# HGRN2 decay sums in a two-layer decoder step: one scan per head replaced by two half-length scans outward from the chunk middles, the key's factor folded into tanh and an exponential's bias, a new issue order for layer 1

## The chip, the cores and the metric

The program runs on all 8 cores of one Trainium2 chip. Each core takes one prompt of 2048 tokens and 16 of the 128 sample tokens; the cores exchange nothing. The metric is the device time of the slowest core in microseconds (us).

## The reference

Only layer 1 changes (HGRN2, 16 heads with 128 key and 128 value channels, chunks in the reference of 64 tokens). For each head:

```python
g = jnp.logaddexp(jnp.log(lb), jnp.log1p(-lb) + jax.nn.log_sigmoid(fx))   # log of the forget gate f
k = (1.0 - lb) * jax.nn.sigmoid(-fx)                                      # = 1 - f
bcum = cumsum(g)                            # inside a chunk
o_inter = (q * exp(bcum)) @ S               # q is scaled by 128 ** -0.5
a[t, s] = sum_k q[t,k] * k[s,k] * exp(bcum[t,k] - bcum[s,k])   # s <= t
S_new = exp(b_last) * S + (k * exp(b_last - bcum)).T @ v
o = rmsnorm_per_head(o_inter + a @ v) * c_norm_w * silu(gate)
```

The 128 sample tokens take one step of the same recurrence, each with its own state S.

## The kernel before

The prompt is worked off in two passes of 1024 tokens (`ps` 0 and 1; `TH` is 1024). A pass runs layer 0, a seam, layer 1 (`layer_c` on every engine) and a seam. The sample tokens' HGRN2 step lies in layer 1 of pass 1 (tiles `hs_*`, columns `TH:TH+NS`), and the state update of layer 0 for the samples (Mamba-2, 32 units, tiles `s_*`) in layer 1 of pass 0, on GpSimd and on SyncE's DMA queue.

In `layer_c` the 1024 tokens of a head are 8 chunks of 128. Channels lie on the partitions, time on the free axis. The stages of a head h, with the names that the code, the order tables and this text use:

- `g`, `f`, `q`: TensorE projects gate, forget input and query into PSUM (L739, 16 matmuls of 512 columns each); `v0`, `v1` (L1206) project the values of a pair of heads. ScalarE takes them out: Silu into `c_sgate` (L1639), Tanh of half the forget input into `c_sg` (L1648), a cast into `c_q` (L1677), a copy into `vtm` (L1685).
- `ln`: `c_g` = Ln(scale * tanh + bias) (L1670), the log of the forget gate.
- `B`: one VectorE scan sums `c_g` over the whole 1024 tokens into `c_B` (L2193).
- `gm`: the sums at the chunks' middles are copied to `c_mid` (L2200, L2201) and subtracted from every token's sum (L2202), so that exponents stay small to both sides of a middle. `sc` (L2208) is the difference of neighbouring middles, `sce` (L1697) its exponential.
- `k`: VectorE turns the tanh in `c_sg` into 1 - f (L2187).
- `e1`, `em`: ScalarE takes exp(+) into `c_B` (L1700) and exp(-) into `c_g` (L1703).
- `q`, `kt` on VectorE: `c_q` = `c_q` * QSCALE * `c_B` (L2221) and `c_kt` = `c_sg` * `c_g` (L2228).
- TensorE: `A` (L1235) key times query, `kt` (L1225) key transposes, `kv` (L1245) key times value, `o` (L1255, L1256) the output, `hn` (L1264) the sum of squares over channels. ScalarE's `kt` (L1709) copies the transposes, `o` (L1735) squares the output, `hn` (L1741, L1750) makes the root. VectorE's `A` (L2234) masks, `kv` (L2254, eight steps) and `S` (L2260, L2262, L2265) carry the state, `og` (L2271) and `fin` (L2288) finish the head.
- Samples of pass 1: `fs` (projections), `hk` (TensorE L1277, VectorE L2215), `hkv` (TensorE L1286, two groups of 8; VectorE L2242), `hd` (ScalarE L1715, decay of 8 of the 16 states), `hl` (GpSimd L2369, the other 8), `hc` (L1719), `ho`, `hns`. The states of all 16 samples of a head lie in one buffer, `hs_S`; SyncE stores it and loads the next head's.
- Units of pass 0: `su` is GpSimd's part (L2347, L2349, L2352, L2356), `sr` VectorE's reduction (L2156). `s_S` has two buffers. GpSimd's last operation of a unit waits for the reduction of the unit before. At every fourth unit SyncE first waits for the unit before, and then loads `s_Bb` and `s_Cb` ahead of `s_S`.
- `op`: eight blocks of the output projection (L909) for the first eight heads, inside the heads from the ninth on.

Every engine works its own list in order. `head_order` makes it: each stage has a number per engine and pass (`HEAD0`, `HEAD1` and so on), a stage of head h gets h plus that number, and the list is sorted by it. Numbers of different engines aren't on one clock: only the order inside an engine counts. PSUM is taken in pairs of banks, handed out in turn: `P` has two pairs for all projections and the samples' small products, so a projection waits until the one two before it has been taken out.

## Time and profile before

| | |
|---|---|
| median of 3 runs | 1985.23 us (1977.31 to 1989.73) |
| profiled execution, its own time | 1983.48 us |
| its span on the slowest core (core 0) | 1982.1 us |
| spans of the other cores | 1960.5 to 1980.7 us |
| layer 1 of pass 0, in the trace | about 481 to 886 us |
| layer 1 of pass 1 | about 1405 to 1875 us |
| granted TensorE clock, mean | 0.912 |

All durations below are from core 0 of this one execution. In a row of busy times by stretch the columns are the stretch, its length, the busy times of PE (TensorE), PEld (its weight loads), DVE (VectorE), ACT (ScalarE) and POOL (GpSimd), the granted clock, the DMA engines' share and GB/s. In a row of waits the engine and operation that waited stand left of the arrow, what it waited for right of it, then the sum in us, the number of times and the longest. In a row of a group: line, engine, operation, output and inputs, form and count, then busy us and mean ns of one, then the idle time just before them.

### The profile page before, as it was taken

What the parts mean: (1) busy time and instruction counts of PE and PEld (TensorE: products, weight loads), DVE (VectorE), ACT (ScalarE), POOL (GpSimd) and SP (SyncE); (2) the same over time, 40 slices, a digit from 0 to 9 for tenths busy, and PEclk for the clock granted to TensorE, in tenths of its full rate; (3) what the DMA queues carried; (4) which work ended last, traced back from release to release, by engine and by line L of the source; (5) the groups of instructions that cost most, each with busy time, mean ns of one, the idle gap of its engine ahead of it and who ended that gap; (6) DMA issues with size and microseconds to landing.
All of it is one profiled execution on the core that took longest, in us unless ns stands there. A gap on an engine that the chain in (4) does not pass through costs nothing.

```text
span 1982.1 us, 31535 instructions; the slowest of 8 cores (1960.5 to 1982.1 us)
## 1 busy us (share of the span) xinstructions
PE 1570.0 (79%) x10475; PEld 860.2 (43%) x10650; DVE 1319.0 (67%) x2000; ACT 1160.2 (59%) x1682; POOL 320.4 (16%) x265
## 2 busy tenths in 40 slices
PE   4899776776877798869689986677788788987587
PEld 4344343333544454444434433333455454554344
DVE  3566599743887866974545569964587776787645
ACT  3688456632765645653458855653476775577323
POOL 1000000000565554600000000000111101111000
PEclk9899887896999899879989998789998989998698
DMA  9032620245676576535602361033566556656422
GB/s 193 12 49 38 96 44 1 33 53 64 103 107 107 97 127 98 110 72 131 149 1 31 55 117 22 1 56 52 64 129 128 118 128 107 112 124 139 96 38 87
DMA packets 230866, 162.92 MB, mean 82 GB/s; under 512 B 8547, under 2 KB 222863, under 8 KB 230646
## 3 DMA queue, kind: packets, MB, share of 16 engines
q0 software_dynamic: 114448, 80.26, 30.9%
q1 hardware_dynamic: 116262, 80.66, 15.3%
q8 instruction: 89, 1.46, 0.3%
q14 instruction: 67, 0.55, 0.1%
HBM read 205.65 MB, written 35.82 MB: 122 GB/s over the span
## 4 chain that ended last, share of the span: by engine, by line
PE 47%; DVE 18%; issue 14%; ACT 8%; DMA 8%; POOL 4%; DVEq 1%; SPq 0%; ACTq 0%; another core or an unknown queue 0%; POOLq 0%
PE pb L739 16%; PE pb L1034 5%; PE pb L1077 5%; PE pb L909 5%; DMA s_S<-sbs 4%; PE pb L1206 3%; DMA wb<-ab_w_out 2%; PE pb L853 2%; DVE c_U L2254 2%; DVE c_B L2193 2%; PE pb L879 1%; ACT sq L1348 1%; PE pb L728 1%; DVE xnT L1820 1%; DMA bss<-s_S 1%
## 5 line engine op out<-in xcount | busy, mean ns | idle before, releaser
L739 PE MATMUL pb<-xnT,wb 128*128 128x512 bf16 x2364 | 563.9, 393 | 11.9 <-DVE hs_lm L2215 3.1
L739 PEld LDWEIGHTS pb<-xnT,wb 128*128 128x128 bf16 x2432 | 240.4, 101 | 304.1 <-issue 52.1
L1034 PE MATMUL pb<-mixT,wb 128*128 128x512 bf16 x499 | 125.2, 409 | 16.3 <-DVE mixT L2288 8.1
L909 PE MATMUL pb<-mixT,wb 128*128 128x512 bf16 x499 | 116.7, 390 | 19.3 <-DMA wb<-ab_w_out 13.4
L1206 PE MATMUL pb<-wb,xnT 128*128 128x256 bf16 x1024 | 124.7, 283 | 2.0 <-ACT rstd L1373 2.0
L1077 PE MATMUL pb<-xnT,wb 128*128 128x512 bf16 x499 | 123.5, 389 | 2.6 <-DVE hT L1971 1.6
L2336 POOL DMA_DIRECT2D wb<-c_w_in x64 | 57.8, 908 | 389.8 <-PE pb L728 185.6
L1206 PEld LDWEIGHTS pb<-wb,xnT 128*128 128x128 bf16 x1024 | 103.7, 102 | 22.5 <-issue 2.1
L2077 DVE TENSOR_TENSOR plesg<-plesg,pb 128x512 f32<-128x512 f32 x64 | 44.0, 687 | 91.5 <-ACT plesg L1601 86.8
L1601 ACT ACTIVATE plesg<-pb 128x512 f32<-128x512 f32 x64 | 38.1, 597 | 103.5 <-PE pb L1077 99.7
L2254 DVE SCALAR_TENSOR_TENSOR c_U<-c_U,c_sce,pb 128x128 f32<-128x128 f32 x224 | 77.7, 347 | 23.3
L1971 DVE TENSOR_TENSOR hT<-hT,pb 128x1024 f32<-128x1024 f32 x32 | 39.0, 1219 | 80.0 <-PE pb L1034 80.0
L2193 DVE TENSOR_TENSOR_SCAN c_B<-onesF,c_g 128x1024 f32<-128x1024 f32 x32 | 74.7, 2335 | 26.3 <-ACT c_g L1670 26.3
L1571 ACT CAST xnT<-hT 128x1024 bf16<-128x1024 f32 x32 | 33.4, 1045 | 98.1 <-DVE hT L1971 98.1
L1034 PEld LDWEIGHTS pb<-mixT,wb 128*128 128x128 bf16 x512 | 52.3, 104 | 84.9 <-issue 36.6
L909 PEld LDWEIGHTS pb<-mixT,wb 128*128 128x128 bf16 x512 | 50.1, 100 | 80.5 <-issue 27.3
L2336 POOL DMA_DIRECT2D wb<-ab_w_in x18 | 15.8, 886 | 414.5 <-PE pb L728 229.9
L1735 ACT ACTIVATE c_osq<-pb 128x1024 bf16<-128x1024 f32 x32 | 32.8, 1024 | 73.5 <-PE pb L1256 73.4
L1077 PEld LDWEIGHTS pb<-xnT,wb 128*128 128x128 bf16 x512 | 50.1, 99 | 58.4 <-issue 7.6
L1954 DVE TENSOR_TENSOR hT<-hT,pb 128x1024 f32<-128x1024 f32 x32 | 38.9, 1217 | 52.8 <-PE pb L909 52.8
L1685 ACT CAST vtm<-pb 128x1024 bf16<-128x1024 f32 x32 | 32.3, 1008 | 66.0 <-PE pb L1206 66.0
L981 PE MATMUL pb<-wb,xnT 128*128 128x512 bf16 x248 | 64.4, 414 | 7.1 <-DVE hT L1971 3.8
(338 smaller groups left out, 3500.3 us busy)
## 6 DMA issues: line engine op xcount, KB each, us to landing
wb<-c_w_in POOLq DMA_DIRECT2D x64, 512.0 KB, 10.4
wb<-ab_w_in POOLq DMA_DIRECT2D x18, 1024.0 KB, 12.6
hs_S<-sc SPq DMA_DIRECT2D x32, 512.0 KB, 5.8
cs<-hs_S SPq DMA_DIRECT2D x32, 512.0 KB, 3.8
xin<-xp SPq DMA_DIRECT2D x4, 2048.0 KB, 14.5
wb<-ab_w_out POOLq DMA_DIRECT2D x8, 1024.0 KB, 14.7
wb<-ple_gate POOLq DMA_DIRECT2D x8, 1024.0 KB, 9.4
s_S<-sbs SPq DMA_DIRECT2D x32, 256.0 KB, 4.6
```

The lines of the kernel that those rows point to most:

```text
L739: i = T.matmul(pb[:, 512 * u:512 * u + 512], lhsT=wt[:, kc, fcol:fcol + 128], rhs=xnT[:, kc, 512 * u:512 * u + 512], start=kc == 0, stop=k ...
L853: i = T.matmul(pb[:, t0:t0 + 512], lhsT=dgB[s][:, kk, :], rhs=bx[s][:, t0 + kk:t0 + kk + 512], start=kk == 0, stop=kk == 3)
L909: i = T.matmul(pb[:, t0:t0 + 512], lhsT=w[:, k, (c % 4) * 128:(c % 4) * 128 + 128], rhs=mixT[:, slots[k], t0:t0 + 512], start=k == 0, stop ...
L981: i = T.matmul(pb[:, 512 * gg:512 * gg + 512], lhsT=xnT[:, kc, cs], rhs=wz[:, kc, :], start=kc == 0, stop=kc == 7)
L1034: i = T.matmul(pb[:, 512 * c:512 * c + 512], lhsT=w[:, k, f0:f0 + 128], rhs=mixT[:, slot(k), 512 * u:512 * u + 512], start=k == 0, stop=k ...
L1077: i = T.matmul(pb, lhsT=weight(key)[:, kc, (c % 4) * 128:(c % 4 + 1) * 128], rhs=xnT[:, kc, 512 * u:512 * u + 512], start=kc == 0, stop=kc ...
L1206: i = T.matmul(pb[:, j * 256:(j + 1) * 256], lhsT=xnT[:, kc, t0:t0 + 128], rhs=wv[:, kc, :], start=kc == 0, stop=kc == 7)
L1971: V.tensor_tensor(out=h2, in0=h2, in1=pb.rearrange("p (c t) -> p c t", t=512), op=ALU.add).then_inc(*d_out.up(name, ps, 1, c2, u))
L2077: V.tensor_tensor(out=plesg[c % 2][:], in0=plesg[c % 2][:], in1=pb, op=ALU.mult).then_inc(*d_ple.up(ps, layer, u, c, 0))
L2193: V.tensor_tensor_scan(out=c_B[s][:], data0=onesF[:, 0:1].to_broadcast([128, TH]), data1=c_g[s][:, 0:TH], initial=0.0, op0=ALU.mult, op1=A ...
L2254: V.scalar_tensor_tensor(out=c_U[:, j, :], in0=c_U[:, j - 1, :] if j else Sc[:, h, :], scalar=c_sce[s][:, j:j + 1], in1=pb[:, j * 128:(j + ...
L2336: G.dma_start(out=weight(key), in_=src).then_inc(*w_in[PLACES[done][0]].up(key))
```

## The change

1. The decay sums are made outward from each chunk's middle. `zone` is a mask of ones with a zero at the start of every 64. Two scans of 512 elements, with `zone` as the multiplier, restart at every half chunk: one runs backward over all first halves and subtracts, one forward over all second halves and adds. For this ScalarE's `ln` writes `c_g` with all first halves in front and all second halves behind (`by_half`). `gm`, `c_mid` and the whole-tile subtraction are gone; two small memsets are added.
2. `k` is gone for the prompt: the tanh changes its sign, `em` gets ln((1-lb)/2) as bias (computed once at the start), and the key product becomes (tanh + 1) * `c_g`. For the 16 sample columns `k` stays.
3. QSCALE moves from the query product to ScalarE's copy of the query.
4. `em` is made before `e1`; `c_sgate` has two buffers and no longer three.
5. The tables of `head_order` have new numbers for both passes.

```diff
 HEAD0 = {
-    "pe": {"f": 0.0601, "g": 0.1265, "q": 0.573, "A": 1.1439, "kt": 1.1901, "kv": 1.4094, "o": 1.974, "hn": 2.0235},
...
+    "pe": {"g": -0.2376, "f": -0.1473, "q": 0.156, "kt": 0.8608, "A": 0.8688, "kv": 1.1081, "o": 1.6273, "hn": 1.779},
...
+        zone = r.take("zone", [128, 8, 64])
...
+                act.wait_ge(*d_dv.at("half"))
+                A.activation(out=dv[:, 64:80], in_=dv[:, 32:48], func=AF.Ln).then_inc(*a_dv.up("lnk"))
...
-                        if h > 2:
-                            act.wait_ge(*d_f1.at("s" if ps else ps, h - 3))
+                        if h > 1:
+                            act.wait_ge(*d_f1.at("s" if ps else ps, h - 2))
...
-                        A.activation(out=c_sg[s][:, 0:TH], in_=pb, func=AF.Tanh, scale=0.5).then_inc(*a_f.up(ps, h))
+                        A.activation(out=c_sg[s][:, 0:TH], in_=pb, func=AF.Tanh, scale=-0.5).then_inc(*a_f.up(ps, h))
...
-                        A.activation(out=c_g[s][:, 0:n], in_=c_sg[s][:, 0:n], func=AF.Ln, scale=dv[:, 32 + h:33 + h], bias=dv[:, 16 + h:17 + h]).then_inc(
+                        A.activation(out=by_half(c_g[s][:, 0:TH]), in_=in_time(c_sg[s][:, 0:TH]), func=AF.Ln, scale=dv[:, 48 + h:49 + h], bias=dv[:, 16 + h:17 + h]).then_inc(
...
-                        A.copy(out=c_q[s][:], in_=pb).then_inc(*a_q.up(ps, h))
+                        A.mul(out=c_q[s][:], in_=pb, mul=QSCALE).then_inc(*a_q.up(ps, h))
...
+                        A.activation(out=in_time(c_g[s][:, 0:TH]), in_=by_half(c_B[s][:, 8:]), func=AF.Exp, scale=-1.0, bias=dv[:, 64 + h:65 + h]).then_inc(*a_em.up(ps, h))
...
-                        V.tensor_tensor_scan(out=c_B[s][:], data0=onesF[:, 0:1].to_broadcast([128, TH]), data1=c_g[s][:, 0:TH], initial=0.0, op0=ALU.mult,
+                        V.memset(c_B[s][:, 519:520], 0.0).then_inc(*d_B.up(ps, h, 0))
+                        V.tensor_tensor_scan(out=c_B[s][:, 518:6:-1], data0=zone[:].rearrange("p j t -> p (j t)"), data1=c_g[s][:, 511::-1], initial=0.0,
+                                             op0=ALU.mult, op1=ALU.subtract).then_inc(*d_B.up(ps, h, 1))
+                        V.tensor_tensor_scan(out=c_B[s][:, 520:1032], data0=zone[:].rearrange("p j t -> p (j t)"), data1=c_g[s][:, 512:TH], initial=0.0,
+                                             op0=ALU.mult, op1=ALU.add).then_inc(*d_B.up(ps, h))
...
-                        V.tensor_tensor(out=c_g[s][:, 0:TH].rearrange("p (j t) -> p j t", t=128), in0=B3, in1=B3[:, :, 63:64].to_broadcast([128, NCH, 128]),
...
+                        V.tensor_tensor(out=c_sc[s][:], in0=c_B[s][:, 519:1032:64], in1=c_B[s][:, 7:520:64], op=ALU.subtract).then_inc(*d_sc.up(ps, h))
+                        dve.wait_ge(*d_sc.at(ps, h))
+                        V.memset(c_B[s][:, 71:456:64], 0.0).then_inc(*d_g.up(ps, h))
...
-                        V.scalar_tensor_tensor(out=c_q[s][:], in0=c_q[s][:], scalar=QSCALE, in1=c_B[s][:], op0=ALU.mult, op1=ALU.mult).then_inc(*d_q.up(ps, h))
+                        V.tensor_tensor(out=in_time(c_q[s][:]), in0=in_time(c_q[s][:]), in1=by_half(c_B[s][:, 8:]), op=ALU.mult).then_inc(*d_q.up(ps, h))
...
-                        V.tensor_tensor(out=c_kt[s][:], in0=c_sg[s][:, 0:TH], in1=c_g[s][:, 0:TH], op=ALU.mult).then_inc(*d_kt.up(ps, h))
+                        V.scalar_tensor_tensor(out=c_kt[s][:], in0=c_sg[s][:, 0:TH], scalar=1.0, in1=c_g[s][:, 0:TH], op0=ALU.add, op1=ALU.mult).then_inc(*d_kt.up(ps, h))
```

What the new tables move is seen in the engines' lists. The first place is TensorE in pass 0, from the end of one head's `o` to the next head's `kv` and what follows, before (`c_osq` is read by `hn`, `c_kt` with `identB` by `kt`, with `c_q` by `A`, `c_ktm` by `kv`, `xnT,wb` is a projection):

```order
L1256 MATMUL pb<-c_q_149,c_Sbf 128x128
L1264 MATMUL pb<-c_osq,onesB 128x512 x2
L739 MATMUL pb<-xnT,wb 128x512 x32
L1235 MATMUL pb<-c_q_159,c_kt_160 128x128 x8
L1225 MATMUL pb<-identB,c_kt_160 128x128 x8
L1245 MATMUL pb<-vtm_146,c_ktm 128x128 x8
L1206 MATMUL pb<-wb,xnT 128x256 x32
```

The same place on TensorE after the change, where the code's lines are 8 further on:

```order
L1264 MATMUL pb<-c_q_149,c_Sbf 128x128
L747 MATMUL pb<-xnT,wb 128x512 x16
L1272 MATMUL pb<-c_osq,onesB 128x512 x2
L747 MATMUL pb<-xnT,wb 128x512 x16
L1233 MATMUL pb<-identB,c_kt_159 128x128 x8
L1243 MATMUL pb<-c_q_158,c_kt_159 128x128 x8
L1253 MATMUL pb<-vtm_146,c_ktm 128x128 x8
```

One of the two projections (it is `g`) moved between `o` and `hn`, and `kt` moved ahead of `A`.

The second place is ScalarE in pass 1, before, from the copy of the values to the decay of the sample states (`c_osq` is the square `o`, `c_B` is `e1`, `c_g` is `em`, `c_rs` is `hn`, `hs_S` is `hd`):

```order
L1685 CAST vtm_146<-pb 128x1024
L1735 ACTIVATE c_osq<-pb 128x1024
L1700 ACTIVATE c_B_148<-c_g_145 128x1024
L1703 ACTIVATE c_g_145<-c_g_145 128x1024
L1741 ACTIVATE c_rs<-pb 128x1024
L1746 ACTIVATE c_rs<-pb 128x16
L1750 ACTIVATE c_rs<-c_rs 128x1040
L1697 ACTIVATE c_sce_153<-c_sc_152 128x9
L1639 ACTIVATE c_sgate_166<-pb 128x1024
L1715 ACTIVATE hs_S<-hs_S,hs_eg_176 128x128 x8
```

The same place on ScalarE after:

```order
L1714 ACTIVATE c_g_145<-c_B_148,dv 128x1024
L1710 ACTIVATE c_sce_152<-c_sc_151 128x9
L1698 CAST vtm_146<-pb 128x1024
L1717 ACTIVATE c_B_148<-c_B_148 128x1024
L1749 ACTIVATE c_osq<-pb 128x1024
L1729 ACTIVATE hs_S<-hs_S,hs_eg_174 128x128 x8
L1755 ACTIVATE c_rs<-pb 128x1024
L1760 ACTIVATE c_rs<-pb 128x16
L1764 ACTIVATE c_rs<-c_rs 128x1040
L1649 ACTIVATE c_sgate_163<-pb 128x1024
```

Both exponentials now stand ahead of the square, and the decay of the sample states ahead of `hn` and Silu.

The third place is VectorE in pass 1, before, between two chains of the state (`c_U` is `kv`, `c_Sbf` and `Sc` are `S`):

```order
L2254 SCALAR_TENSOR_TENSOR c_U<-c_U,c_sce_163,pb 128x128 x7
L2260 TENSOR_SCALAR c_Sbf<-Sc,c_sce_163 128x128
L2262 TENSOR_TENSOR c_Sbf<-c_U,c_sce_163 128x896
L2265 TENSOR_SCALAR Sc<-c_U,c_sce_163 128x128
L2193 SCALAR_TENSOR_TENSOR c_B_148<-onesF,c_g_145 128x1024
L2187 TENSOR_SCALAR c_sg_144<-c_sg_144,dv 128x1040
L2200 COPY c_mid_151<-c_B_148 128x8
L2201 COPY c_mid_151<-c_B_148 128x1
L2202 TENSOR_TENSOR c_g_145<-c_B_148 128x1024
```

The same place on VectorE after:

```order
L2264 SCALAR_TENSOR_TENSOR c_U<-c_U,c_sce_161,pb 128x128 x7
L2208 MEMSET c_B_148 128x1
L2209 SCALAR_TENSOR_TENSOR c_B_148<-zone,c_g_145 128x512
L2211 SCALAR_TENSOR_TENSOR c_B_148<-zone,c_g_145 128x512
L2201 TENSOR_SCALAR c_sg_144<-c_sg_144,dv 128x16
L2217 TENSOR_TENSOR c_sc_151<-c_B_148 128x9
L2219 MEMSET c_B_148 128x7
L2270 TENSOR_SCALAR c_Sbf<-Sc,c_sce_161 128x128
L2272 TENSOR_TENSOR c_Sbf<-c_U,c_sce_161 128x896
L2275 TENSOR_SCALAR Sc<-c_U,c_sce_161 128x128
```

The state's end (`S`) now stands behind the next head's scans, `k` and `sc`, and `k` covers 16 columns.

## Rows read from the trace of the kernel before

**Rows 1.** The page: its header and the engines' busy times.
```profile
span 1982.1 us, 31535 instructions; the slowest of 8 cores (1960.5 to 1982.1 us)
...
PE 1570.0 (79%) x10475; PEld 860.2 (43%) x10650; DVE 1319.0 (67%) x2000; ACT 1160.2 (59%) x1682; POOL 320.4 (16%) x265
```

**Rows 2.** Busy times by stretch: layer 1 of pass 0 and of pass 1.
```profile
481.00:886.00 405.00, 324.44 (x2082) 192.57 (x2114) 310.00 (x401) 244.36 (x243) 207.96 (x158) 0.91 0.64 104
1405.00:1875.00 470.00, 379.26 (x3131) 230.44 (x3179) 344.29 (x465) 305.73 (x502) 67.98 (x50) 0.92 0.63 120
```

**Rows 3.** Waits in layer 1 of pass 0.
```profile
POOL s_S L2347 <- DMA s_S<-sbs: 86.2, 11, 14.4
...
POOL s_SC L2356 <- DVE s_yT L2156: 37.8, 11, 7.3
...
PE pb L1235 <- DVE c_kt L2228: 26.9, 8, 7.9
DVE s_yT L2156 <- POOL s_SC L2356: 26.0, 7, 7.6
...
PE pb L1264 <- ACT c_osq L1735: 19.6, 14, 1.6
PE pb L1245 <- ACT c_ktm L1709: 17.0, 13, 1.4
```

**Rows 4.** Waits in layer 1 of pass 1.
```profile
PE pb L1286 <- ACT c_sgate L1639: 23.2, 15, 1.6
...
PE pb L1264 <- ACT c_osq L1735: 20.1, 13, 1.6
...
PE pb L1277 <- DVE c_sg L2187: 15.0, 10, 4.8
```

**Rows 5.** Groups of VectorE by form, layer 1 of pass 0.
```profile
L2193 DVE TENSOR_TENSOR_SCAN c_B<-onesF,c_g 128x1024 f32<-128x1024 f32 x16 | 36.5, 2281 | 16.2 <-ACT c_g L1670 16.2
...
L2202 DVE TENSOR_TENSOR c_g<-c_B 128x1024 f32<-128x1024 f32 x16 | 23.7, 1481 | 0.0
L2187 DVE TENSOR_SCALAR c_sg<-c_sg,dv 128x1024 f32<-128x1024 f32 x16 | 22.2, 1388 | 0.0
```

**Rows 6.** Groups of VectorE by form, layer 1 of pass 1.
```profile
L2202 DVE TENSOR_TENSOR c_g<-c_B 128x1024 f32<-128x1024 f32 x16 | 19.4, 1210 | 0.0
L2187 DVE TENSOR_SCALAR c_sg<-c_sg,dv 128x1040 f32<-128x1040 f32 x16 | 18.8, 1177 | 0.0
```

**Rows 7.** A VectorE group of 512 elements, layer 0 of pass 0 (250 to 480 us).
```profile
L2031 DVE TENSOR_TENSOR ytmp<-Sssm,eall 128x512 f32<-128x512 f32 x15 | 10.3, 684 | 0.0
```

**Rows 8.** Groups of ScalarE by form, layer 1 of pass 0.
```profile
L1648 ACT ACT_TABLE_LOAD x16 | 20.5, 1283 | 6.2 <-PE pb L739 6.0
...
L1670 ACT ACTIVATE c_g<-c_sg,dv 128x1024 f32<-128x1024 f32 x16 | 19.9, 1241 | 0.2
...
L1703 ACT ACTIVATE c_g<-c_g 128x1024 f32<-128x1024 f32 x16 | 16.9, 1057 | 1.5
```

**Rows 9.** DMA issues in pass 0: queue, count, size, median us to landing.
```profile
s_S<-sbs SPq DMA_DIRECT2D x32, 256.0 KB, 4.6
...
s_Bb<-scr_bc SPq DMA_DIRECT2D x8, 256.0 KB, 6.2
```

**Rows 10.** ScalarE in order of time, one head of pass 1: start us, us, operation.
```profile
1761.29 1.05 ACT L1700 ACTIVATE c_B<-c_g 128x1024 f32<-128x1024 f32 x1
...
1770.54 2.43 ACT L1715 ACTIVATE hs_S<-hs_S,hs_eg 128x128 f32<-128x128 f32 x8
```

**Rows 11.** GpSimd and VectorE in order of time in that head.
```profile
1755.91 2.48 POOL L2369 TENSOR_TENSOR hs_S<-hs_S,hs_eg 128x1024 f32<-128x1024 f32 x1 [14.35 <-DMA hs_S<-sc]
...
1756.62 2.33 DVE L2187 TENSOR_SCALAR c_sg<-c_sg,dv 128x1040 f32<-128x1040 f32 x1
```

**Rows 12.** TensorE in order of time in that head: a projection (`f`), 15 of its 16 matmuls recorded.
```profile
1744.95 3.40 PE L739 MATMUL pb<-xnT,wb 128*128 128x512 bf16 x15
```

**Rows 13.** The loads of the sample states `hs_S`, whole program.
```profile
DMA to landing us min/median/max: 4.2/5.8/12.9
```

More of the change, by code:

```diff
@@ L518, in write_program @@
         r = Region(scratch)
-        c_sg, c_g, c_B, c_q, c_sgate, c_kt, c_mid, c_sc, c_sce, vtm, hs_vs = ([] for _ in range(11))
+        c_sg, c_g, c_B, c_q, c_sgate, c_kt, c_sc, c_sce, vtm, hs_vs = ([] for _ in range(10))
         for i in range(2):
@@ L524, in write_program @@
             hs_vs.append(r.take(f"hs_vs{i}", [16, 256], BF16))
-            c_B.append(r.take(f"c_B{i}", [128, TH]))
+            c_B.append(r.take(f"c_B{i}", [128, 8 + TH]))
             c_q.append(r.take(f"c_q{i}", [128, TH], BF16))
             c_kt.append(r.take(f"c_kt{i}", [128, TH], BF16))
-            c_mid.append(r.take(f"c_mid{i}", [128, 10]))
             c_sc.append(r.take(f"c_sc{i}", [128, 9]))
             c_sce.append(r.take(f"c_sce{i}", [128, 9]))
-        for i in range(3):
+        for i in range(2):
             c_sgate.append(r.take(f"c_sgate{i}", [128, NCOL], BF16))
+        zone = r.take("zone", [128, 8, 64])
         c_At = r.take("c_At", [128, NCH, 128], BF16)
@@ L2131, in layer_c @@
                 n = ncols_late(ps)
-                for s in range(2):
-                    V.memset(c_mid[s][:, 0:1], 0.0).then_inc(*d_sc.up(ps, "0", s))
+                V.memset(zone[:], 1.0).then_inc(*d_con.up("one", ps))
+                dve.wait_ge(*d_con.at("one", ps))
+                V.memset(zone[:, :, 0:1], 0.0).then_inc(*d_con.up("zone", ps))
                 if ps == 1:
```

87 lines of the change are left out of this document (39 added, 48 removed), and 17 rows, old and new, of tables (HEAD0, HEAD1).

## The prediction

> **What bounds the kernel now.** I read the page's header first [rows 1]: TensorE is the busiest engine, 1570 of 1982 us, VectorE comes second with 1319 us. No engine is full over the whole span, so the two stretches that the change touches have to be read alone. In the stretch view [rows 2] layer 1 of pass 0 takes 405 us with TensorE busy for 324.4, so 80.6 us of TensorE idle; layer 1 of pass 1 takes 470 us with 379.3 busy, 90.7 idle. VectorE is busy for 310.0 and 344.3. No engine is the bound there: what can be won is TensorE's idle time, 171 us at most, and the view of waits says who makes it.
>
> In pass 0 [rows 3] TensorE waits 19.6 us (14 times, 1.4 us each) for the square between `o` and `hn`, and 17.0 us (13 times, 1.3 us each) for the copy of the transposed keys between `kt` and `kv`: two bubbles in every head that come from the order of TensorE's own list. Another 26.9 us in 8 longer waits, up to 7.9 us, are for `c_kt`. Behind these stands a second chain, the 32 sample units: GpSimd waits 86.2 us for the load of `s_S` and 37.8 us for VectorE's reduction, VectorE 26.0 us for GpSimd. The waits in both directions say that heads and units run at almost the same pace and hold each other up by turns.
>
> In pass 1 [rows 4] the waits are short and regular: 23.2 us of `hkv` for Silu (15 times; the second group needs the pair of banks that Silu empties), 20.1 us between `o` and `hn`, 15.0 us of `hk` for VectorE's `k`.
>
> **VectorE's work.** Per head of pass 0 the change removes L2202 (1.48 us) and L2187 (1.39 us) [rows 5], in pass 1 1.21 and 1.18 us [rows 6]; the two small copies to `c_mid` I leave out. What it adds: a second scan. An operation of 512 elements takes 684 ns [rows 7], one of 1024 takes 1210 [rows 6], so an instruction's fixed part is 2 x 684 - 1210 = 158 ns. The two half scans should cost the old 2.28 us [rows 5] plus 0.16. The two memsets, and in pass 1 the `k` of 16 columns, I take at that fixed part, 0.16 us each. Net: 2.87 - 0.48 = 2.4 us per head in pass 0 (38 us), 2.39 - 0.64 = 1.75 us in pass 1 (28 us), together 66 us less busy time. No row shows a scan that runs backward, or strided halves on ScalarE. Nothing in the trace makes them cheaper; the bound above is that the backward half takes as long as the old whole scan, 1.1 us more per head or 36 us. I take zero, since the multi-dimensional L2202 keeps the pace of a flat operation. The query product swaps one two-input form for another and the key product too; I take both as unchanged.
>
> **ScalarE's work.** In pass 0 the tanh loads its own table once per head [rows 8], because `sce` and the copy stand between it and Silu; with `g` and `f` adjacent that load (1.28 us, 16 times, 20.5 us) goes. The bias of `em` costs about half of what two per-partition operands add to L1670 against L1703, (1241 - 1057) / 2 = 92 ns, 3 us in all. ScalarE is busy for 244 of 405 us, so these are mostly off the path. At the start of the program one more Ln with a table load costs 1 to 2 us.
>
> **Pass 0, what reaches the end.** TensorE's list now has a projection of 3.4 us [rows 12] between `o` and `hn`; the square needs 1.4, so that bubble (19.6 us) goes. `A`, now behind `kt`, covers about 0.45 us of the next one, 13 x 0.45 = 6 us. Together 25 us. But the units don't get faster by it. At each fourth unit SyncE fetches `s_Bb` (6.2 us to landing) and `s_Cb` ahead of `s_S` (4.6) [rows 9], and VectorE, whose list holds the reductions between the heads' work, can't pass by a late one. So about one unit in four is paced by the transfers, and three by the heads: I count three quarters of 25, 19 us, and give 4 back as longer waits of VectorE for GpSimd: **-15 us**. The bounds: 0, if the units set the pace all the time, and -38, if all that GpSimd waits for VectorE goes.
>
> One rule of the chip bears on this. The trace shows L2202 at 1481 ns beside GpSimd's units and 1210 in pass 1 [rows 5, 6], and L2187 at 2.33 us [rows 11] against a mean of 1.18, in a head where GpSimd works on `hs_S` from 1755.9 to 1758.4 us, over the same time. The Trainium skill, "SBUF — State Buffer", section "Who interferes with whom", says why: VectorE's second port is GpSimd's, an operation in a two-port mode locks it whole, and one with two SBUF inputs contends with GpSimd's reads; by this rule each removed instruction also frees GpSimd for its length, and the trace agrees on VectorE's side.
>
> **Pass 1.** The order of TensorE's list stays the same but for `A`, now ahead of `hkv`. It fills 0.45 us of the 1.6 us wait for Silu: 15 x 0.45 = -7. The wait of `hk` goes, since `k` shrinks to 16 columns and the scans no longer stand behind `S`: -15. Against it: `e1` (1.05 us) [rows 10] now stands ahead of the square. In every second head the copy of the values, which waits for TensorE, comes before `e1`, so the square and with it `hn` comes up to 1 us late: 8 x 1 = +8. `S`, now behind scans, `k` and `sc` (about 3 us), must be done when TensorE comes to `o`; between lie a query and a value projection, 7 us, so it costs nothing, unless VectorE is late already. `hd` (2.43 us) [rows 10] moves from behind Silu to ahead of `hn`; TensorE's projection `g` covers about that much: +3. Sum **-11 us**. Two gate buffers: Silu of head h must wait for `og` of head h-2, which stands a few microseconds ahead of it in VectorE's list; no cost, and one if `og` gets late.
>
> **Ends.** At a layer's end nothing covers the last head's chain; it is shorter by one L2202, 1.2 us a pass: **-3 us** for both, **+1** at the start.
>
> **Sum.** -15 - 11 - 3 + 1 = -28 us. Against the profiled execution's own time: 1983.5 - 28 = 1955.5; this execution lies 1.7 us under the median of the runs, so the forecast is **1957 us**, own range 1940 to 1970. About 1% (20 us) is what a measurement of this kernel can tell from no change.
>
> **Rivals.**
> - **The waits only move (0.23).** In pass 0 the units hold the pace all the time; for it speak the 86.2 us of waits for `s_S`, which nothing here shortens. In pass 1 the square and `hd` eat what `hk` and `hkv` give; or the backward scan costs up to its bound. Pass 0 gives 3, pass 1 gives 5: 1985 - 8 = 1977 us.
> - **All of VectorE's time counts (0.19).** If VectorE is what holds heads and units, as the 26.9 and 37.8 us of waits suggest, the 66 us go whole: 1985 - 66 = 1919 us. In sentences of the page only: if GpSimd is freed as the Trainium skill says, the units shrink too, and that is the way to this case. Against it: VectorE is busy for no more than 77% of either stretch.
> - **Slower, by ScalarE in pass 1 (0.11).** `hd` waits for the load of `hs_S`, which takes 5.8 us to landing and up to 12.9 [rows 13], and behind it now stand `hn`, Silu and the key copy, for which TensorE waits. From the moment that `hd` begins after TensorE's `hn` has ended, every head pays: `hd`'s 2.43 us in full, 16 x 2.43 = 39, and the load's lateness on top. Before, Silu stood ahead of it. With -15, -3 and +1 of the rest: 1985 + 39 - 17 = 2007 us, and more if loads are late. Against it: the samples' exponential, a query and a value projection of TensorE and the square all lie between the load's earliest start and `hd`, more than the median load takes.
> - The forecast's own case has 0.48.
>
> **How the numbers follow.** The range that leaves out no more than 2 in 10 reaches from the larger gain to the no-change case with its bound of the scan: 1920 to 1990 us. Faster by over 1% (under 1965): 0.19 and most of the forecast's 0.48, 0.59. Within 1%: 0.23 and the rest of the forecast's case, less what lies near the edge, 0.29. Slower: 0.12.
>
> **What the changed profile would show.** No `c_mid`, no L2202; half scans near 1.2 us each, and the backward one not longer; VectorE's busy time down by about 66 us. In pass 0 no wait of TensorE for `c_osq`, 32 table loads on ScalarE, more wait of VectorE for GpSimd, units ending at nearly the same pace. In pass 1 no wait of `hk` for `c_sg`, `hkv` waiting 1.1 us for Silu, `hn` waiting longer. The prediction is wrong if `hd` shows idle time for a load ahead of it, if `og` holds Silu up, if GpSimd's units get markedly shorter, or if the clock granted in either stretch moves from 0.91 by more than 0.02, which alone is worth 0.02 / 0.91 of 324 or 379 us, 7 to 8 us each.

## The result, and the profile after

The kernel after takes 1974.1 us (median of 20 runs, 1968.2 to 2120.9) against 1983.1 us before (20 runs). The ratio is 0.9961, 95% interval 0.9944 to 0.9979, or 7.7 us less, where 28 were forecast: the direction held, the size did not, and 1957 us was not reached. The ratio leaves out the executions in which a die runs at a lower clock; they reach far above the medians, in one kernel below (`hl_and_v`) more often than not, and there the profiled execution is compared.

The page after: header and busy times (for rows 1).

```profile
span 1979.7 us, 31702 instructions; the slowest of 8 cores (1950.6 to 1979.7 us)
...
PE 1582.5 (80%) x10650; PEld 860.1 (43%) x10650; DVE 1262.5 (64%) x1984; ACT 1150.6 (58%) x1685; POOL 313.9 (16%) x265
```

VectorE has lost 56.5 us of busy time, of the 66 forecast, and TensorE's share has hardly moved. This slowest core is also an outlier of its execution, so a comparison of one core of before with one of after would mislead. The trace holds all eight; from here on a stretch of layer 1 is taken on each core from ScalarE's first Tanh or Silu to the start of the last head's `fin`, and its mean over the eight cores is given. From core to core the stretches have a standard deviation of mostly 2 to 7 us (from the shortest core to the longest up to 23), so a mean is good to about 1 to 2.5.

| mean of 8 cores, us | before | after | difference |
|---|---|---|---|
| start to layer 1 of pass 0 | 487.5 | 488.8 | +1.3 |
| layer 1, pass 0 | 391.2 | 376.4 | -14.8 |
| between | 530.0 | 530.4 | +0.4 |
| layer 1, pass 1 | 449.6 | 451.2 | +1.6 |
| rest | 114.3 | 114.9 | +0.6 |
| span | 1972.6 | 1961.7 | -10.9 |

All of the gain is in pass 0, and it is the 15 us of the forecast. Pass 1, from which 11 were expected, gave nothing. The rows of the two stretches on the slowest core (for rows 2; same columns):

```profile
481.00:876.00 395.00, 323.15 (x2120) 191.07 (x2119) 273.38 (x385) 225.49 (x228) 202.69 (x158) 0.91 0.66 106
1397.00:1872.00 475.00, 384.37 (x3167) 231.49 (x3168) 323.58 (x464) 313.20 (x518) 66.08 (x49) 0.91 0.61 119
```

Waits after, layer 1 of pass 0, slowest core (for rows 3):

```profile
POOL s_S L2357 <- DMA s_S<-sbs: 137.6, 15, 27.5
...
DVE s_yT L2170 <- POOL s_SC L2366: 38.8, 9, 11.8
...
PE pb L1253 <- DVE c_At L2244: 29.2, 13, 4.2
POOL s_SC L2366 <- DVE s_yT L2170: 20.0, 6, 5.0
...
PE pb L1243 <- DVE c_q L2232: 18.8, 7, 9.9
...
PE pb L1272 <- ACT c_osq L1749: 2.5, 2, 1.3
PE pb L1253 <- ACT c_ktm L1723: 2.2, 1, 2.2
```

The two bubbles of rows 3 are gone: `hn` for the square, `kv` for the key copy. In place of the second one `kv` now waits 29.2 us for VectorE's mask (`c_At`). `A`, `kv` and `hn` share one pair of banks (group `A`), and with `A` directly ahead of `kv` the mask has no cover. GpSimd waits longer for `s_S` than before (137.6 us against 86.2 on the slowest cores, 117 against 79 in the mean).

Waits after, layer 1 of pass 1, slowest core (for rows 4):

```profile
ACT c_g L1714 <- DVE c_B L2219: 36.4, 16, 2.8
...
PE pb L1272 <- ACT c_osq L1749: 20.2, 14, 1.7
PE pb L1294 <- ACT c_sgate L1649: 18.6, 14, 2.3
...
PE pb L1285 <- ACT vtm L1698: 11.3, 8, 1.9
...
PE pb L1263 <- DVE Sc L2275: 9.0, 7, 1.7
PE pb L1243 <- ACT c_rs L1760: 8.4, 3, 5.3
```

`hk` no longer waits for VectorE's `k`, but for the copy of the values (L1285 <- L1698). The first row says why that copy is late: ScalarE stands still 36.4 us, in every one of the 16 heads, in front of `em` (L1714), for the scans and what follows them. Before, no such row existed. One head in order of time on each engine (start us, us, operation); first VectorE, then GpSimd:

```profile
1653.82 1.22 DVE L2209 TENSOR_TENSOR_SCAN c_B<-zone,c_g 128x512 f32<-128x512 f32 x1
...
1654.95 2.85 DVE L2211 TENSOR_TENSOR_SCAN c_B<-zone,c_g 128x512 f32<-128x512 f32 x1
1657.73 0.27 DVE L2201 TENSOR_SCALAR c_sg<-c_sg,dv 128x16 f32<-128x16 f32 x1
```

```profile
1654.04 2.69 POOL L2379 TENSOR_TENSOR hs_S<-hs_S,hs_eg 128x1024 f32<-128x1024 f32 x1 [2.18 <-ACT c_osq L1742]
```

And ScalarE:

```profile
1653.61 0.22 ACT L1705 ACTIVATE hs_eg<-c_g 128x16 f32<-128x16 f32 x1
...
1658.39 1.15 ACT L1714 ACTIVATE c_g<-c_B,dv 128x1024 f32<-128x1024 f32 x1 [2.47 <-DVE c_B L2219]
...
1661.84 1.01 ACT L1698 CAST vtm<-pb 128x1024 bf16<-128x1024 f32 x1 [1.15 <-PE pb L1214]
```

`eg` (L1705) stands directly behind `ln` in the new table, and GpSimd's `hl` waits for it in the code (the view names L1742, which ended 0.14 us later on the same engine); `ln` releases the scans. The two start within 0.3 us of each other. The half scan that starts while `hl` runs takes 2.85 us instead of 1.20, and `em` and the copy behind it come that much later. By line (ns: shortest, median, longest, then the starts of the first and the last):

```profile
L2209 DVE TENSOR_TENSOR_SCAN c_B<-zone,c_g x16: 1219/1226/2833, 1415.9 to 1833.2; 128x512 f32<-128x512 f32 x16
```

```profile
L2211 DVE TENSOR_TENSOR_SCAN c_B<-zone,c_g x16: 1192/2852/2855, 1417.1 to 1834.3; 128x512 f32<-128x512 f32 x16
```

On this core 12 of the 16 heads have a stretched half scan (L2211 in 11, L2209 in one). Four have none: in three of them `hl` was released by its load and not by `eg`, in the fourth it ran 1.9 us and was done before the second half scan began. The shortest times, 1.22 and 1.19 us, settle the open price: a backward scan costs 0.03 us more than a forward one.

### The profile page after: what moved, and what is told of

Read it like the earlier page. It is cut to its first block, busy times and chain, and to the rows that moved or that the text cites. A ratio compares the mean times of both kernels' runs of the same rounds, so it can differ in the third digit from the quotient of the medians.

```text
span 1979.7 us, 31702 instructions; the slowest of 8 cores (1950.6 to 1979.7 us)
## 1 busy us (share of the span) xinstructions
PE 1582.5 (80%) x10650; PEld 860.1 (43%) x10650; DVE 1262.5 (64%) x1984; ACT 1150.6 (58%) x1685; POOL 313.9 (16%) x265
## 4 chain that ended last, share of the span: by engine, by line
PE 43%; DVE 18%; issue 15%; DMA 10%; ACT 10%; POOL 3%; DVEq 1%; ACTq 0%; SPq 0%; POOLq 0%
PE pb L747 15%; PE pb L1085 5%; PE pb L1042 5%; PE pb L917 5%; DMA s_S<-sbs 4%; DMA wb<-ab_w_out 2%; DVE c_B L2211 2%; DVE c_U L2264 2%; PE pb L861 2%; PE pb L887 1%; PE pb L1214 1%; ACT sq L1358 1%; DVE xnT L1834 1%; PE pb L736 1%; PE pb L775 1%
## 5 line engine op out<-in xcount | busy, mean ns | idle before, releaser
L747 PE MATMUL pb<-xnT,wb 128*128 128x512 bf16 x2432 | 581.3, 395 | 3.6 <-DVE xnT L1834 1.4
L917 PE MATMUL pb<-mixT,wb 128*128 128x512 bf16 x512 | 118.7, 389 | 18.6 <-DMA wb<-ab_w_out 12.4
L1085 PE MATMUL pb<-xnT,wb 128*128 128x512 bf16 x512 | 123.6, 385 | 1.6 <-DVE hT L1985 1.6
L1985 DVE TENSOR_TENSOR hT<-hT,pb 128x1024 f32<-128x1024 f32 x32 | 39.0, 1219 | 78.3 <-PE pb L1042 78.3
L2252 DVE TENSOR_TENSOR hs_S<-hs_S,pb 128x1024 f32<-128x1024 f32 x32 | 38.9, 1221 | 62.0 <-PE pb L1294 62.0
L1698 ACT CAST vtm<-pb 128x1024 bf16<-128x1024 f32 x32 | 32.1, 1004 | 75.1 <-PE pb L1214 75.1
L775 PE MATMUL pb<-sq,onesB 128*128 128x512 bf16 x64 | 29.0, 461 | 57.8 <-ACT sq L1358 57.7
L2379 POOL TENSOR_TENSOR hs_S<-hs_S,hs_eg 128x1024 f32<-128x1024 f32 x16 | 37.1, 2320 | 238.7 <-ACT c_osq L1742 155.4
L1690 ACT ACTIVATE c_q<-pb 128x1024 bf16<-128x1024 f32 x32 | 32.8, 1023 | 71.7 <-PE pb L747 71.7
```

Source lines behind the costliest of these rows:

```text
L747: i = T.matmul(pb[:, 512 * u:512 * u + 512], lhsT=wt[:, kc, fcol:fcol + 128], rhs=xnT[:, kc, 512 * u:512 * u + 512], start=kc == 0, stop=k ...
L775: T.matmul(pb[:, :], lhsT=onesB[:], rhs=sq[:, c % 4, :], start=c == 0, stop=c == 7).then_inc(*p_nrm.up(ps, w, u, c))
L917: i = T.matmul(pb[:, t0:t0 + 512], lhsT=w[:, k, (c % 4) * 128:(c % 4) * 128 + 128], rhs=mixT[:, slots[k], t0:t0 + 512], start=k == 0, stop ...
L1085: i = T.matmul(pb, lhsT=weight(key)[:, kc, (c % 4) * 128:(c % 4 + 1) * 128], rhs=xnT[:, kc, 512 * u:512 * u + 512], start=kc == 0, stop=kc ...
L1985: V.tensor_tensor(out=h2, in0=h2, in1=pb.rearrange("p (c t) -> p c t", t=512), op=ALU.add).then_inc(*d_out.up(name, ps, 1, c2, u))
```

## The experiments

All are edits of the kernel after, unless said otherwise. The passes are the means defined above, in us; the ratio is to the kernel before, with its interval. There are sixteen of them.

| kernel | ratio | pass 0 | pass 1 |
|---|---|---|---|
| before | 1 | 391.2 | 449.6 |
| after | 0.9961 (0.9944-0.9979) | 376.4 | 451.2 |
| `hl_after_scans` | 0.9875 (0.9855-0.9896) | 373.0 | 433.9 |
| `v_before_em` | 0.9913 (0.9883-0.9944) | 370.9 | 445.5 |
| `hd_behind_silu` | 0.9934 (0.9907-0.9960) | 374.6 | 446.8 |
| `S_before_B` | 1.0094 (1.0067-1.0121) | 372.6 | 480.6 |
| `hl_after_S` | 0.9865 (0.9835-0.9896) | 374.1 | 428.0 |
| `hl_and_v` | profile only, slowest core 1965.7 | 373.0 | 446.9 |
| `old_orders` | 0.9919 (0.9889-0.9949) | 375.8 | 444.0 |
| `g_behind_hn` | 0.9969 (0.9952-0.9986) | 374.9 | 449.4 |
| `no_reload` | 0.9832 (0.9778-0.9887) | 349.0 | 448.1 |
| `pad_before_scans` | 1.0020 (0.9988-1.0051) | 387.4 | 449.7 |
| `pad_behind_fin` | 1.0049 (1.0024-1.0075) | 392.8 | 448.1 |
| `hl_S_hd` | 0.9817 (0.9765-0.9868) | 372.5 | 427.9 |
| `no_reload_g` | 0.9891 (0.9805-0.9976) | 352.2 | 448.9 |
| `before_no_reload` (from before) | 0.9909 (0.9887-0.9930) | 368.6 | 447.2 |
| `early_reload` | 0.9865 (0.9840-0.9890) | 352.6 | 451.1 |
| `all_edits` | 0.9739 (0.9689-0.9789) | 354.1 | 427.7 |

Kernels with pass 0 unchanged read 370.9 to 376.4 there, and with pass 1 unchanged 448.1 to 451.2: differences below 5 us say nothing.

No experiment holds the clock. TensorE has the same matmuls in all of them, but is busy for a longer or shorter time: busy time times granted clock (means) stays at 286 to 293 us in pass 0 and at 337 to 341 in pass 1, while the clock goes from 0.897 to 0.971 and from 0.885 to 0.948. So a part of each difference below is TensorE's own time, and it is given where it matters; the rest is time in which TensorE isn't busy.

### Pass 1: where did the 11 us go?

**`hl_after_scans`**

```diff
                 if st == "hl":
                     pool.wait_ge(*a_hs.at("eg", h))
                     pool.wait_ge(*hS_in[0].at(h))
+                    pool.wait_ge(*d_B.at(1, h))
```

> The kernel after, with one more wait: in pass 1 GpSimd's decay of eight sample states (hl) also waits for the scans (B) of the same head. In the trace of the kernel after one of the two half scans of nearly every head of pass 1 takes 2.85 us and not 1.2, at the time in which hl runs. Theory 1 (contention on the path): both half scans go to 1.2 us, VectorE's busy time in pass 1 falls by 20 us, ScalarE's wait for the scans falls by about 1.6 us a head, the wait of hk for the copy of the values (10.7 us, mean over the cores) goes below 5, and layer 1 of pass 1 gets 8 to 15 us shorter, 2 to 4 of them given back if hl is late for hkv. Theory 2 (the order of ScalarE's list makes the loss, not the stretch): the scans get short as well, but the layer gets shorter by no more than 4 us.

One wait more, and pass 1 is 17.3 us shorter (5.8 of them in TensorE's busy time, the clock granted at 0.936 against 0.923); the whole run took 1959.6 us, close to what the forecast had for the change. Theory 1 holds, and by more than it said. Its rows by line on the slowest core; the scans, then the first operation of `S`, in three answers:

```profile
L2209 DVE TENSOR_TENSOR_SCAN c_B<-zone,c_g x16: 1219/1226/1227, 1412.6 to 1811.6; 128x512 f32<-128x512 f32 x16
```

```profile
L2211 DVE TENSOR_TENSOR_SCAN c_B<-zone,c_g x16: 1197/1198/1201, 1413.7 to 1812.7; 128x512 f32<-128x512 f32 x16
```

```profile
L2270 DVE TENSOR_SCALAR c_Sbf<-Sc,c_sce x16: 278/1705/1709, 1436.5 to 1834.7; 128x128 bf16<-128x128 f32 x16
```

and the two waits that shrank:

```profile
ACT c_g L1714 <- DVE c_B L2219: 12.1, 16, 1.2
...
PE pb L1285 <- ACT vtm L1698: 3.1, 8, 0.4
```

One step of the theory failed: VectorE's busy time in pass 1 fell by 4.8 us, not by 20. The stretch moved from the scan to `S` (0.28 to 1.71 us). It is about as long as before and costs less, because ScalarE waits for the scans and not for `S`; `o` does wait for `S`, 9.8 us in all.

**`hl_after_S`**: the added wait is on `S` of the head before, `d_Sb.at(1, h - 1)` (for head 0 on its scans).

> The kernel after, with hl of pass 1 waiting for S of the head before (for head 0 for its scans). With hl behind the scans alone, the stretch of about 1.2 us a head did not go away: it fell on the first operation of S, and the layer still got 17.7 us shorter (mean of the cores). Theory 1 (a stretch costs what stands behind it): now it falls on what follows S, the samples' hk or nothing, because VectorE idles there; S is short again, o's wait for S (9.8 us) falls below 5, and the layer is 2 to 6 us shorter than with hl behind the scans. Rival: hl gets late, hkv's addition and the load of the next states with it, and the layer is 0 to 8 us longer than with hl behind the scans.

Pass 1 at 428.0 us, 5.9 less than with `hl` behind the scans alone, as theory 1 had it; the wait of `o` for `S` is 3.2 us instead of 9.5 in the kernel after (means), and VectorE's busy time now falls by 23 us (315.9 to 293.0): the stretch is gone altogether. The trace shows what runs beside `hl` (VectorE, then GpSimd):

```profile
1643.21 1.22 DVE L1968 TENSOR_TENSOR hT<-hT,pb 128x1024 f32<-128x1024 f32 x1 [0.25 <-PE pb L917]
```

```profile
1643.11 1.89 POOL L2380 TENSOR_TENSOR hs_S<-hs_S,hs_eg 128x1024 f32<-128x1024 f32 x1 [6.36 <-DVE Sc L2275]
```

Both take their usual time side by side. L1968 reads one input from SBUF and one from PSUM (`pb`); the half scan reads two from SBUF, as the scan of before did.

**`v_before_em`**: `em`, `sce` and `e1` of pass 1 from -0.1811, -0.1209, -0.0507 to -0.045, -0.044, -0.043 in ScalarE's table.

> The kernel after, with em, sce and e1 of pass 1 behind the copies of the values in ScalarE's list (before, they also stood behind the copies in every second head), and nothing else moved. Theory 2 (em waits 2.2 us a head for VectorE's scans and holds the copies of the values, hk and the square up): hk's wait for the copy (10.7 us) goes, the wait of hn for the square stays or falls, layer 1 of pass 1 5 to 10 us shorter. Theory 1 (the stretched scan is what is late): the keys and queries now come later, and what hk gains is lost at kt and A: within 3 us of the kernel after, or longer.

5.7 us shorter, within the range of the second theory; the wait of `hk` for the copy fell to 3.1 us, but that of `hn` for the square rose from 20.9 to 27.2, where the theory had it stay or fall. (In the kernel before, `em` and `e1` stood behind a copy in every head, not in every second, as the three lists show for one.) Taken alone this would have named ScalarE's order as the cause. **`hl_and_v`** puts both edits together:

> Two edits together: hl behind the scans, and em, sce and e1 of pass 1 behind the copies of the values. Alone they took 17.7 and 6.6 us from layer 1 of pass 1. If both remove the same wait (the copies, held by em, which waits for the stretched scan), together they give no more than the first alone, about 434 us for the layer, or some us longer, because short scans leave em nothing to wait for. If they are two causes, the sum: about 427 us.

446.9 us: 13 us longer than `hl_after_scans` alone. 6.9 of the 13 are TensorE's busy time, the clock granted at 0.922 against 0.936. With short scans, moving `em` behind the copies only does harm (`hn` waits 29.0 us for the square, against 18.8). The order of `em` was good for short scans and bad for stretched ones; its gain alone was a repair of the other fault.

**`hd_behind_silu`**: `hd` from 0.1543 to 0.38, behind Silu of the next gate.

> The kernel after, with ScalarE's decay of eight sample states (hd) of pass 1 back behind Silu of the next gate, where it stood in the kernel before. Theory 3 (hd ahead of hn and Silu costs a part of the loss): the waits of A for hn's read (4.7 us) and of hkv for Silu (18.3 us) fall, the layer gets 3 to 6 us shorter. The rival: hkv's addition then waits for hd as before (34.6 us of VectorE in the kernel before), and the layer gets 0 to 5 us longer.

4.4 us shorter, at the edge of what the means can tell. The waits of `A` for `hn`'s read (4.7 us) and part of `hkv`'s (18.3 to 16.2) went, and `kv` waits 9.1 us for the mask (3.0 before the edit). The addition of `hkv` waits 31.5 us for `hd` again, as the rival said, but the pass isn't longer for it. The wait of `A` has a cause of its own: `hd`, where it stands in the kernel after, waits for the load of `hs_S` for 1.9 to 9.8 us by core (5.5 in the mean), and on each core `A` waits nearly as long (1.6 to 8.4 us); the kernels with `hd` behind Silu have next to none of either. **`hl_S_hd`**, both edits:

> Two edits of pass 1 together: hl waits for S of the head before, and hd stands behind Silu. Alone they took 23.2 and 4.4 us from layer 1 of pass 1 (mean of the cores). If they act on different waits, the layer takes about 424 us and the run 1948 to 1952 us. If the second gave its gain only because the stretched scan held all else, the layer stays at 428 us or gets longer.

427.9 us in pass 1, as `hl_after_S` alone (428.0); the lower median (1947.7) is not told apart from it. What `hd`'s place costs once the scans are short is within the noise.

**`S_before_B`**: VectorE's `S` of pass 1 from 0.5177 to 0.45, ahead of the next head's scans.

> The kernel after, with VectorE's S (the end of the state's chain) of pass 1 ahead of the next head's scans again, as in the kernel before. The wait of o for S (9.5 us, 7 times) should go. Theory 4 (this wait is a part of the loss): layer 1 of pass 1 4 to 9 us shorter. Theory 1: the scans start 1.6 us later in each head, ScalarE's em with them, and the layer gets within 2 us of the kernel after, or 3 to 8 us longer; if the later start takes the scans out of hl's way, the stretched half goes and this shows as scans of 1.2 us.

29 us longer, which neither theory had. The wait of `o` for `S` did go (2.2 us), but the scans start later; they are stretched in three to seven heads, and the rest of the stretch now falls on `S`' last operation, ahead of them (mean 1.20 us):

```profile
L2275 DVE TENSOR_SCALAR Sc<-c_U,c_sce 128x128 f32<-128x128 f32 x16 | 19.2, 1202 | 0.0
```

ScalarE's wait in front of `em` grew from 35.9 to 55.4 us (means), so scans that come late make the layer longer in the tables of after. Of the 29 us 15.5 are TensorE's busy time, the clock granted at 0.885 against 0.923, and 13.9 time in which it isn't busy; why the clock fell was not tested. The kernel before had this very order, and its stretches too, on the same operation and on `k`:

```profile
L2265 DVE TENSOR_SCALAR Sc<-c_U,c_sce 128x128 f32<-128x128 f32 x16 | 12.7, 792 | 0.0
```

ScalarE never waited for VectorE in front of `e1` there: it came to `e1` after a copy of values, for which it waited 37.5 us on TensorE (15 times, mean of the cores). That this is why the stretches cost nothing is argued and not shown.

### Pass 0: why 15 us?

**`old_orders`**: the arithmetic of after with the tables of before (without `gm`; `sc` in its place; `em` ahead of `e1`, and `kt` of VectorE ahead of `q`).

> The arithmetic of the kernel after (half scans, no k, no whole-tile subtraction, two gate buffers) with the order tables of the kernel before; only em stands ahead of e1 and kt ahead of q on VectorE, since em no longer reads what e1 wrote. My account of pass 0: most of its 14.8 us comes from the order of TensorE's list (g between o and hn, kt ahead of A), so here pass 0 gets 2 to 8 us shorter than before, with o to hn and kt to kv waits back (18 and 17 us). In pass 1 hk waits for VectorE's k as before but less, hl meets the scans in few heads, and the layer is 5 to 12 us shorter than before. Whole: 1968 to 1978 us. Rival (the time is VectorE's, the orders give nothing): pass 0 12 us or more shorter here as well.

Pass 0 takes 375.8 us, as with the new tables, and the whole run 1965.5 us, below the range expected and 8.6 under the kernel after; pass 1 is 7 us shorter there. TensorE waits as in the kernel before (slowest core):

```profile
PE pb L1255 <- ACT c_ktm L1725: 18.2, 14, 1.3
PE pb L1274 <- ACT c_osq L1751: 17.8, 14, 1.3
```

My account of pass 0 falls: both bubbles are back, and nothing is lost. Against the kernel before, the wait of `A` for VectorE's products is what shrank (26.1 to 15.5 us), and TensorE is busy for 4.4 us less (clock 0.935 against 0.919); together that is 15.0 of the 15.4 us. **`g_behind_hn`** (`g` of TensorE in pass 0 from -0.2376 to -0.22) brings only the first of them back:

> The kernel after, with TensorE's projection g of pass 0 back behind hn. Theory (the forecast's): the wait of hn for the square (2.6 us) is back at 18 to 20 us, and pass 0 gets 8 to 16 us longer. Rival (the sample units or VectorE set the pace of pass 0): the wait is back, others get shorter by as much, and pass 0 stays within 4 us.

374.9 us: the bubble (18.7 us) costs nothing. TensorE's waits for VectorE are 11.8 us shorter in exchange (55.7 to 43.9). Two things could stand behind this: the sample units, or the clock, which was granted at 0.943 in this stretch against 0.922 (means), with TensorE 4.3 us less busy for the same matmuls. **`no_reload`** loads `s_Bb` and `s_Cb` for the first unit only:

```diff
-                    pool.wait_ge(*bc_in.at(g, q))
+                    pool.wait_ge(*bc_in.at(0, 0))
...
-                if n % 4 == 0:
+                if n == 0:
```

> The kernel after, in which pass 0 loads s_Bb and s_Cb for the first sample unit only; the later units work with these values, and the layer-0 state update of the samples is not the reference's. The old tables with the new arithmetic and the new tables gave the same pass 0 (375.8 and 376.4 us, mean of the cores), and g behind hn brought the wait for the square back (18.7 us) without making the pass longer, so something else than TensorE's order paces it. Theory U (the units' transfers pace it): without the reloads GpSimd's wait for s_S (117 us) falls by 30 us or more, and pass 0 gets 8 to 20 us shorter. Theory V (VectorE's own chain paces it): within 3 us.

Pass 0 falls to 349.0 us, 27 less and more than theory U had; 8.6 of it is TensorE's busy time (clock 0.956 against 0.922). The waits of GpSimd turn over (slowest core; compare the 137.6 and 20.0 us of the kernel after):

```profile
POOL s_SC L2366 <- DVE s_yT L2170: 93.4, 24, 9.3
POOL s_S L2357 <- DMA s_S<-sbs: 27.2, 4, 23.1
```

Now the units wait for the heads, not for their data. The same edit in the kernel before:

> The kernel before, without the reloads of s_Bb and s_Cb behind the first unit (the samples' layer-0 update is not the reference's). In the kernel after the reloads cost pass 0 27 us. If they bound both kernels alike, pass 0 falls from 391 to 364 to 368 us and the change is worth 15 to 18 us in either setting. If heads and orders held the kernel before and the transfers only the one after, it falls by less than 12 us, and the change would have been worth 30 us or more without the transfers.

368.6 us, 22.6 less, just outside the first range. The reloads bound both kernels; without them the change would be worth 19.6 us in pass 0 instead of 14.8. And with `g` behind hn in the kernel without reloads:

> As without the reloads of s_Bb and s_Cb (only the first unit loads them, so the samples' layer-0 update is not the reference's), and with g of pass 0 back behind hn. With the reloads, g's place was worth nothing (374.9 against 376.4 us). If that was because the units' transfers set the pace, the bubble before hn costs its price now: pass 0 goes from 349 us to 358 or more. If the clock that TensorE is granted gives the bubble back (0.943 against 0.921 there), it stays within 4 us of 349.

352.2 us, 3.2 more and within the 4 of the clock's case, for a bubble of 18.6 us. So the transfers are not what makes the bubble free. 3.9 us come back as TensorE's busy time (302.6 to 298.7, the clock granted at 0.971 against 0.956), and 8.9 us by shorter waits elsewhere (TensorE isn't busy for 53.5 us against 46.4, although 16.0 more stand at `hn`); 5.4 of these are waits for VectorE. Most of the time after the bubble was going to be spent waiting, to a good part for VectorE.

**`pad_before_scans`** and **`pad_behind_fin`** test VectorE's own weight:

```diff
+    if ps == 0:
+        for i in range(2):
+            V.tensor_tensor(out=zone[:], in0=zone[:], in1=zone[:], op=ALU.mult).then_inc(*d_con.up("pad", h, i))
+            dve.wait_ge(*d_con.at("pad", h, i))
```

> The kernel after, with two extra VectorE products of 512 elements (zone times itself, which changes nothing; 0.68 us each, 22 us in all, more beside GpSimd) ahead of the scans of every head of pass 0. Theory V: pass 0 gets 12 to 25 us longer, as the arithmetic alone had made it 15.4 us shorter for 47 us less of VectorE. Theory U: 0 to 5 us longer.

> The same two products, but behind fin in every head of pass 0. If it is the latency from the scans to the keys that counts, this costs less than half of the pad ahead of the scans; if it is VectorE's time as a whole, it costs the same, since fin stands ahead of the mask for which kv waits.

11.0 and 16.4 us longer for 29.7 and 31.0 us of added products (0.93 and 1.01 us each beside GpSimd, not 0.68); VectorE's busy time rose by 23.0 and 30.1 us. The first lies just under the range of its theory, the second is dearer where less was expected: behind `fin` the pad delays the mask, and the wait of `kv` for it goes from 29.5 to 57.5 us. VectorE's time counts for 0.37 to 0.53 of the added length. With `old_orders`, 47.3 us less of it (313.1 to 265.8) gave 15.4 us, 0.33. These shares are not all waits for VectorE: 7.8 of the 11.0 us and 7.7 of the 16.4 are TensorE's busy time, the clock granted at 0.901 and 0.897 against 0.922.

**`early_reload`** keeps all of the computation, and changes what SyncE does at every fourth unit:

```diff
 def ssd_load(n):
     g, q, c = unit(n)
+    if n > 1:
+        sp.wait_ge(*sS_out[n % 2].at(n - 2))
+        sp.wait_ge(*l_smp.at(n - 2, "SC"))
...
+    Q.dma_start(out=s_S[n % 2][:], ...)
     if n % 4 == 0:
...
-            sp.wait_ge(*l_smp.at(n - 1, "SC"))
+            sp.wait_ge(*l_smp.at(n - 1, "xB"))
         Q.dma_start(out=s_Bb[:], ...)
+            sp.wait_ge(*l_smp.at(n - 1, "SC"))
         Q.dma_start(out=s_Cb[:], ...)
-    if n > 1:
-        sp.wait_ge(*sS_out[n % 2].at(n - 2))
-        sp.wait_ge(*l_smp.at(n - 2, "SC"))
...
-    Q.dma_start(out=s_S[n % 2][:], ...)
```

GpSimd waits for `s_Bb` and `s_Cb` on two semaphores, each ahead of the operation that reads the tile. `xB` is the second of a unit's four operations and the only one that reads `s_Bb`.

> The kernel after, computing all of the reference: at each fourth unit SyncE issues the load of s_S first, then that of s_Bb as soon as the third operation of the unit before no longer needs it (it waited for the fourth), then s_Cb, and GpSimd waits for s_Cb only ahead of the operation that reads it. If the transfers' place in the queue is what costs 27 us, half or more of it goes: pass 0 at 355 to 366 us. If it is the bytes, not the wait, that cost, no more than 4 us.

352.6 us, 23.8 less: more than expected, and nearly all that leaving the reloads out gives (7.8 of it in TensorE's busy time, clock 0.952). The same bytes move, so what cost was the waits in the queue: `s_S` stood behind one that it didn't need, and `s_Bb` behind one that was later than it needed. How much each gave was not taken apart.

```profile
POOL s_SC L2367 <- DVE s_yT L2170: 60.1, 17, 8.2
POOL s_S L2357 <- DMA s_S<-sbs: 37.4, 10, 10.7
```

**`all_edits`**: `early_reload`, `hl_after_S` and `hd_behind_silu` together.

> The early reload of pass 0 together with the two edits of pass 1 (hl behind S of the head before, hd behind Silu). The passes don't touch each other, so the sum: 1947.7 us less what the early reload gives, 1930 to 1945 us.

1930.7 us, at the lower end of the range expected, ratio 0.9739: 53 us faster than before and 43 faster than after, with 354.1 and 427.7 us in the two passes. TensorE's share rises from 79% to 81%:

```profile
span 1924.9 us, 31563 instructions; the slowest of 8 cores (1904.0 to 1924.9 us)
...
PE 1551.7 (81%) x10473; PEld 855.5 (44%) x10650; DVE 1243.6 (65%) x1984; ACT 1150.9 (60%) x1685; POOL 309.1 (16%) x265
```

## Why the prediction was wrong, point by point

- **Pass 1, -11 us: wrong, and this is the step that broke the sum; measured +1.6.** `hk`'s wait for `k` went nearly as forecast (15.0 to 3.1 us), but the forecast stopped there, and its -15 became -3.7: `hk` then waited for the copy of the values, 10.7 us against 2.5 before. The order tables showed `em` and `sce` ahead of that copy; I priced `e1` ahead of the square (+8; `hn`'s wait rose by 3.6) and never asked what `em` waits for. Had I, the scans would have been the answer, and the next question which GpSimd work starts with them. `hkv` gained 5.1 us (7 forecast). `S` behind the scans was taken at nothing, with the proviso that VectorE isn't late: `o`'s wait rose from 4.9 to 9.5. `A` waiting for `hn`'s read, 4.7 us, is what I had put at 3 for `hd`, for another reason: `hd` waited for its load. Together: -3.7 - 5.1 + 3.6 + 4.6 + 4.7 = +4; TensorE's waits rose by 2.4 us in all, and the stretch by 1.6. Shown to be the cause is the meeting of `hl` and the scans: its removal alone gives 17 us (a third of it in TensorE's busy time), and without it the pass is 16 to 22 us shorter than before, more than the 11 of the forecast.
- **The stretch itself was in the prediction, in the wrong role.** I read `k` at 2.33 us beside `hl` [rows 11] and counted it as something that the change removes. GpSimd's 1.9 us stay, and hit whatever stands there next. On the slowest core of before, `k` took 0.79 us in 12 heads and 2.33 in four, the last operation of `S` 0.28 in 11 and 1.92 in five, and one scan 4.00 instead of 2.28; after the change the stretch is on a half scan in 12 of 16 heads. The Trainium skill, "SBUF — State Buffer", section "Who interferes with whom", says that a VectorE operation with two SBUF inputs contends with a GpSimd one that reads SBUF, and that one with at most one SBUF input, outside the two-port modes, does not. The trace agrees on both sides: 1.20 against 2.85 us for the half scan, and 1.22 us for L1968, which reads PSUM, beside an `hl` of 1.89.
- **Pass 0, -15 us: the size was right (-14.8), the working was not.** That 15 came out is luck. The bubbles at `hn` and at the key copy went as said, but they were worth nothing: `old_orders` has both and the same time, `g_behind_hn` the first. What is left for the gain is VectorE's shorter work, a third of 47 us, and so the mechanism of the rival in which all of it counts, at a third of that rival's price. The pads bear this out, but `old_orders` also has `em` ahead of `e1` and `kt` ahead of `q`, and the clock was free in all of them, so the share is not shown by itself. The new tables cost 11 us of extra busy time on VectorE (265.8 to 277.2), which is busy together with GpSimd for 156 us and no longer 139, and expose the mask. I had also counted only the key copy in front of `kv`, not the bank pair that the mask must empty.
- **The units** do pace pass 0, through the reloads, as the first section had it: 22.6 us before, 27.4 after. That this was mostly waits in SyncE's queue, unneeded or too late, I had not seen.
- **VectorE's busy time**: pass 0 -36 us, forecast -38; pass 1 -19.5, forecast -28. Without any stretch (`hl_after_S`) it is -42: the 28 counted neither the stretches that the change made nor those that the kernel before had. Half scans at 1.2 us beside no GpSimd work, backward no dearer: right. 32 table loads of ScalarE in pass 0: right. Two gate buffers: Silu waits 0.2 us for `og` in the kernel after, on one core.
- **Ends**: -3 can't be told from the passes; the stretches outside them grew by 1.3, 0.4 and 0.6 us, where +1 was forecast.
- **The rivals.** "The waits only move", at 1977 us, came nearest to 1974, with the reason turned round: it expected pass 1 to give something and pass 0 almost nothing. The slower case by `hd` did not occur at its price of 39 us, but its sign did, which the forecast had named as one of being wrong: ScalarE waited for loads of `hs_S` ahead of `hd`, once or twice a core, 9.8 us in all on the slowest, and TensorE's `A` behind it. The other signs stayed away: the clock moved from 0.919 to 0.922 and from 0.931 to 0.923 (means), and GpSimd was busy for 207 us in pass 0 instead of 213. The four chances add up to 1.01, a slip.

What stays open: why the tables of after, with `hl` out of the way, give 428 us in pass 1 and those of before 444.0 with the same arithmetic was not taken apart; `hl` behind the scans with the old tables was not tried. Neither was any edit with the clock held, so how much of a difference is the wait itself and how much the clock that came with it is open.
